# Turning an expert table in pieces of 1 MB, with another spread of the turns and eight PSUM banks

### What does this kernel compute?

```python
def peer_ffn(h, wq, subkeys, u_tab, v_tab):          # once per layer
    def chunk(xt):
        q = (xt @ wq).reshape(PEER_CHUNK, PEER_HEADS, 2, PEER_HALF)
        sc = jnp.einsum('thpd,hpnd->thpn', q, subkeys)
        ...
        act = jax.nn.gelu(jnp.einsum('thkd,td->thk', u_tab[e], xt))
        return jnp.einsum('thk,thkd->td', g * act, v_tab[e])
```

### Which lines change?

Loads move 1 MB, a pair of two turns, into two buffers instead of 512 KB into four. The two halves of a pair are turned one after the other into one buffer of 1 MB (two instead of three of 512 KB), and four DMAs of 256 KB store it. The transpose now reads every fourth column and writes 256 neighbouring elements for a row, where it read squares of neighbouring columns before. The turns of a level go from 4 to 3, those behind the levels from 8 to 10, those of the opening of attention from 2 to 4, and those of each burst in the output stage from 4 to 6. A stage has eight banks unless told otherwise, six before. `Lsum` takes a part of `mixT` instead of a tensor of its own.

```diff
-TURN_PROJECT, TURN_OPENING, TURN_SCORES, TURN_VALUES = 3, 2, 2, 1
-TURN_GRAMS, TURN_LEVEL, TURN_CHUNKS, TURN_OUT = 1, 4, 8, 4
+TURN_PROJECT, TURN_OPENING, TURN_SCORES, TURN_VALUES = 3, 4, 2, 1
+TURN_GRAMS, TURN_LEVEL, TURN_CHUNKS, TURN_OUT = 1, 3, 10, 6
 
 SLOTS = 4
 PIECE = 2048
@@ -246,7 +246,7 @@
     pass
 
 
-ROWS_IN, ROWS_OUT = 4, 3
+ROWS_IN, ROWS_OUT = 2, 2
 SQUARE = 32
 QUADS = P // SQUARE
 
@@ -254,36 +254,37 @@
 def rows_buffers(c, l, ctx):
 
     r = Rows()
-    r.whole = ctx.enter_context(c.nc.sbuf_tensor(f"rows{l}", [P, ROWS_IN + ROWS_OUT, D], F32))
+    r.whole = ctx.enter_context(c.nc.sbuf_tensor(f"rows{l}", [P, ROWS_IN + ROWS_OUT, PIECE], F32))
     r.came_in, r.turned = r.whole[:, 0:ROWS_IN, :], r.whole[:, ROWS_IN:ROWS_IN + ROWS_OUT, :]
     r.first, r.end = l * NK, (l + 1) * NK
     r.by_dve = r.by_sp = r.first
     c.rows = r
 
 
-def rows_load(c, eng, m):
-
-    j = m % NK
-    eng.dma_start(c.rows.came_in[:, m % ROWS_IN, :], c.dram["u"][m // NK, j // 2, :, (j % 2) * D:(j % 2 + 1) * D]).then_inc(
-        c.rows_came[m % ROWS_IN], 16)
+def rows_load(c, eng, n):
+
+    eng.dma_start(c.rows.came_in[:, n % ROWS_IN, :], c.dram["u"][2 * n // NK, n % (NK // 2)]).then_inc(c.rows_came[n % ROWS_IN], 16)
 
 
 def rows_begin(c, eng):
 
-    for m in range(c.rows.first, c.rows.first + ROWS_IN):
-        rows_load(c, eng, m)
+    for n in range(c.rows.first // 2, c.rows.first // 2 + ROWS_IN):
+        rows_load(c, eng, n)
 
 
 def rows_turn(c, dve, count):
+
 
 
     r = c.rows
     for m in range(r.by_dve, min(r.by_dve + count, r.end)):
-        dve.wait_ge(c.rows_came[m % ROWS_IN], 16 * (m // ROWS_IN + 1))
-        if m >= ROWS_OUT:
-            dve.wait_ge(c.rows_kept[m % ROWS_OUT], 16 * QUADS * (m // ROWS_OUT))
-        out = r.turned[:, m % ROWS_OUT, :].rearrange("p (e k n) -> p k e n", e=QUADS, k=KD)
-        came = r.came_in[:, m % ROWS_IN, :].rearrange("p (k e n) -> p k e n", e=QUADS, k=KD)
+        n, half = divmod(m, 2)
+        if half == 0:
+            dve.wait_ge(c.rows_came[n % ROWS_IN], 16 * (n // ROWS_IN + 1))
+            if n >= ROWS_OUT:
+                dve.wait_ge(c.rows_kept[n % ROWS_OUT], 16 * QUADS * (n // ROWS_OUT))
+        out = r.turned[:, n % ROWS_OUT, :].rearrange("p (e w k f) -> p w k e f", e=QUADS, w=2, k=KD)[:, half]
+        came = r.came_in[:, n % ROWS_IN, half * D:(half + 1) * D].rearrange("p (k i e) -> p k e i", e=QUADS, k=KD)
         c.nc.vector.transpose(out, came).then_inc(c.rows_turned, 1)
     r.by_dve = min(r.by_dve + count, r.end)
 
@@ -292,21 +293,22 @@
 
 
     r = c.rows
-    for m in range(r.by_sp, min(r.by_sp + count, r.end)):
-        sp.wait_ge(c.rows_turned, m + 1)
-        turned = r.turned[:, m % ROWS_OUT, :].rearrange("p (e n) -> p e n", e=QUADS)
-        kept = c.u_rows[m // 2, :, m % 2, :].rearrange("(e i) (q n) -> q i e n", e=QUADS, q=QUADS)
+    end = min(r.by_sp + count, r.end)
+    for n in range(r.by_sp // 2, end // 2):
+        sp.wait_ge(c.rows_turned, 2 * n + 2)
+        turned = r.turned[:, n % ROWS_OUT, :].rearrange("p (e f) -> p e f", f=D // QUADS)
+        kept = c.u_rows[n].rearrange("i w (q f) -> q (i w) f", q=QUADS)
         for q in range(QUADS):
-            sp.dma_start(kept[q], turned[q * SQUARE:(q + 1) * SQUARE]).then_inc(c.rows_kept[m % ROWS_OUT], 16)
-        if m + ROWS_IN < r.end:
-            rows_load(c, sp, m + ROWS_IN)
-    r.by_sp = min(r.by_sp + count, r.end)
+            sp.dma_start(kept[q], turned[q * SQUARE:(q + 1) * SQUARE]).then_inc(c.rows_kept[n % ROWS_OUT], 16)
+        if 2 * (n + ROWS_IN) < r.end:
+            rows_load(c, sp, n + ROWS_IN)
+    r.by_sp = end
 
 
 def rows_end(c, sp):
 
     for i in range(ROWS_OUT):
-        sp.wait_ge(c.rows_kept[i], 16 * QUADS * len(range(i, c.rows.end, ROWS_OUT)))
+        sp.wait_ge(c.rows_kept[i], 16 * QUADS * len(range(i, c.rows.end // 2, ROWS_OUT)))
 
 
 def begin(c):
@@ -403,7 +405,7 @@
 class Stage:
 
 
-    def __init__(self, c, ctx, name, turns, semaphores, banks=6):
+    def __init__(self, c, ctx, name, turns, semaphores, banks=8):
         self.nc, self.ctx, self.name = c.nc, ctx, name
         self.steps = Turns(turns, banks)
         self.bank = [ctx.enter_context(c.nc.psum_tensor(f"{name}_bank{i}", [P, 512], F32)) for i in range(banks)]
@@ -858,7 +860,7 @@
         one_ka = s.sb("one_ka", [P, 2])
         v_tok = s.sb("v_tok", [P, TILES, 2 * P])
         gate, kk, kdsum, y = (s.sb(n, [P, 2, TOK]) for n in ("gate", "kk", "kdsum", "y"))
-        Lsum, kd = s.sb("Lsum", [P, 2, TOK]), s.sb("kd", [P, 2, TOK])
+        Lsum, kd = mixT[:, 4:6, :], s.sb("kd", [P, 2, TOK])
         rate1 = s.sb("rate1", [P, 2, TOK])
 
         AR0 = c.hT[:, 0:4, :].rearrange("p (g w) n -> p g w n", g=2)
```

### Where does the old version spend its time?

How to read it: one execution, slowest core, us unless ns; L and a number is a source line. 1 busy time by engine, 2 the same in 40 slices (tenths; PEclk the granted TensorE clock), 3 DMA queues, 4 the chain that set the end, 5 groups by cost and what they waited for, 6 DMA issues and landing times. The chain is left out here.

```text
span 3687.0 us, 32815 instructions
## 1 busy us (share of the span) xinstructions
PE 2644.4 (72%) x10294; PEld 1502.0 (41%) x10294; DVE 2189.8 (59%) x4600; ACT 674.5 (18%) x1888; POOL 1591.9 (43%) x1578
## 2 busy tenths in 40 slices
PE   4755876756778888888758557758467777777775
PEld 2743766652222333333228447757322222222221
DVE  1567676798644444444455776667985444444445
ACT  1313111211111111111122221113111111111111
POOL 0010000007777777777720100000277777777774
PEclk7866887879999999999979568878799999999998
DMA  9886967729999999999979857974399999999996
GB/s 351 316 280 182 306 214 262 226 92 359 376 407 406 411 411 410 410 410 409 409 292 339 272 175 246 293 250 143 147 352 394 409 409 409 409 407 407 409 407 270
DMA packets 434046, 1206.40 MB, mean 327 GB/s; under 512 B 51658, under 2 KB 185290, under 8 KB 421842
## 3 DMA queue, kind: packets, MB, share of 16 engines
q0 software_dynamic: 221184, 805.40, 55.4%
q1 hardware_dynamic: 210516, 390.41, 31.4%
q10 hardware_dynamic: 2176, 8.49, 0.6%
HBM read 1061.47 MB, written 142.64 MB: 327 GB/s over the span
## 5 line engine op out<-in xcount | busy, mean ns | idle before, releaser
L1858 PE MATMUL acc<-exp_v_in,exp_diag 128*128 128x512 f32 x3072 | 1520.9, 626 | 541.9 <-ACT exp_diag L1827 499.8
L1727 DVE CUSTOM_DVE_ANT_0 exp_u_in<-exp_u_in,h_tok 128x1024 f32<-128x1024 f32 x768 | 940.4, 1225 | 977.3 <-DMA exp_u_in<-u_rows,exp_eid 975.7
L1682 POOL DMA_INDIRECT exp_u_in<-u_rows,exp_eid x768 | 758.5, 988 | 1293.6 <-DVE exp_eid L1802 1032.8
L1858 PEld LDWEIGHTS acc<-exp_v_in,exp_diag 128*128 128x128 f32 x3072 | 542.8, 194 | 1508.5 <-DMA exp_v_in<-in_v,exp_eid 950.4
L1682 POOL DMA_INDIRECT exp_v_in<-in_v,exp_eid x768 | 795.0, 1035 | 234.2 <-issue 167.1
L287 DVE STREAM_TRANSPOSE rows<-rows 128x1024 f32<-128x1024 f32 x256 | 312.4, 1234 | 261.9 <-DMA u_rows<-rows 242.3
L1836 ACT ACTIVATE exp_gel<-exp_dot 128x2 f32<-128x2 f32 x384 | 78.1, 203 | 1706.3 <-DVE exp_dot L1727 1706.3
L1827 ACT ACTIVATE exp_diag<-ident,exp_w 128x128 f32<-128x128 f32 x768 | 260.0, 386 | 0.3
L547 PE MATMUL project_bank<-project_hs,project_ws 128*128 128x384 f32 x960 | 177.6, 347 | 34.7 <-DVE project_hs L535 22.3
L547 PEld LDWEIGHTS project_bank<-project_hs,project_ws 128*128 128x128 f32 x960 | 174.7, 197 | 37.6 <-DVE project_hs L535 22.9
L653 POOL TENSOR_TENSOR att_conv_z<-pT 128x768 f32<-128x768 f32 x2 | 3.6, 1809 | 397.9 <-POOLq L104 397.9
(11 more groups left out here) (294 smaller groups left out, 2529.3 us busy)
## 6 DMA issues: line engine op xcount, KB each, us to landing
u_rows<-rows SPq DMA_DIRECT2D x1024, 128.0 KB, 4.5
rows<-in_u SPq DMA_DIRECT2D x252, 512.0 KB, 6.0
ring<-in_w_ada SPq DMA_DIRECT2D x48, 1024.0 KB, 8.0
ring<-in_w_in SPq DMA_DIRECT2D x20, 1024.0 KB, 9.2
ring<-in_wq SPq DMA_DIRECT2D x16, 1024.0 KB, 6.3
exp_u_in<-u_rows,exp_eid POOLq DMA_INDIRECT x768, 7.9
exp_v_in<-in_v,exp_eid POOLq DMA_INDIRECT x768, 7.9
ring<-in_w_out SPq DMA_DIRECT2D x8, 1024.0 KB, 8.0
```

Source lines behind the costliest of these rows:

```text
L1682: nc.gpsimd.indirect_dma_start(into, None, rows, bass.IndirectOffsetOnAxis(eid[:, t, k:k + 1], 0)).then_inc(landed, 16)
L1727: V.tensor_tensor_reduce(u_of(n), u_of(n), h_tok[:, t, :], 1.0, 0.0, ALU.mult, ALU.add, dot[:, j % 8, n % G:n % G + 1]).then_inc(S["dots"], 1)
L1858: ins = nc.tensor.matmul(acc[2 * t + h][:, :], diag[:, n % DIAGS, :], v_of(n)[:, 512 * h:512 * h + 512], start=(k == 0), stop=(k == ST - 1))
```

### What were the times without the change?

| | |
|---|---|
| time, median of 3 runs | 3710.78 us (3703.74 to 3725.74) |
| the profiled execution: its time, its span | 3689.13 us, 3687.0 us |
| PE busy | 2644.4 us, 72% |
| VectorE (DVE) busy | 2189.8 us, 59% |
| GpSimd (POOL) busy | 1591.9 us, 43% |
| ScalarE (ACT) busy | 674.5 us, 18% |
| DMA over the span | 327 GB/s |

### What did the forecast say?

VectorE's turning was taken to bound the kernel outside the expert loops. Moved turns (12 us net) and cheaper turns (25 us), with coarser buffers and banks unsized, gave about 37 us: 3710.8 - 37 = 3674 us, range 3605 to 3735.

### Faster or slower?

New time over old: 1.0674, so slower.

The changed kernel takes 3958.29 us (median of 4 runs, 3951.74 to 3983.04), the kernel before 3710.65 us: a ratio of 1.0674, 95% interval 1.0615 to 1.0732. It is slower by 6.7%, about 248 us.

What follows compares the result with a forecast made beforehand.

Steps and rivals of the forecast that it cites:

- eats a part: Input buffers: a 1 MB load waits until both halves are turned, taking an unsized part of the 25 us gain.
- The gain from fewer, larger DMAs: Saturated stretches: whole pieces halve SyncE's issues, so a turn costs about 0.1 us less, 25 us over 256 turns.
- the strongest way to the other side: Transpose on VectorE: reading every fourth element might make each turn 0.25 us longer, adding 64 us, giving 3738 us.
- The moved turns: Levels save 64 us; bursts behind them take back 25 us, attention openings 9, output stage 18: net 12 us saved.
- the banks: Levels: two more banks give a little back, unsized, since PE already runs ahead of VectorE there.
- The estimate of 2.2 us for a turn: Attention openings and output-stage bursts: each added turn costs 2.2 us, estimated between full (1.25 us) and drained (about 3.1 us) buffers.
- the time is set by VectorE's turns and its waits for their DMAs: Outside the expert loops: VectorE lags for the turning, 312.4 us of turns plus 242.3 us waiting for earlier turns' stores.

### Why was the prediction wrong?

The prediction was 3674 us, faster by 37 us; the kernel became slower by 248 us, 3958 us. (A turn is the transpose of 512 KB of the table on VectorE, with its load and its stores; a pair of turns is a piece of 1 MB. A burst is a run of turns with next to nothing between them, as behind the levels of the inverse.)

Taken one after the other, the parts of the change cost this: new counts and banks alone 7 us, which is within the noise (3703.7 to 3710.5 us), whole pieces 152 us (to 3862.1 us), the strided read 96 us (to 3958.3 us). That is 255 us; the 248 us are measured against 3710.7 us, to which the kernel before came when it was timed beside the changed one.

**The main cause is the way round of the input buffers, which whole pieces made longer.** A load of 1 MB could go out only when both halves of its buffer had been turned and SyncE had issued the four stores of that pair. With the strided read taken out of the changed kernel, one way round took 14.9 us for the two turns of a buffer, and with two buffers a turn in a burst cost 3.7 us instead of 3.1 us, while the DMA engines fell from 1.00 to 0.95 busy; that kernel took 3862 us, 4.1% (about 152 us) more than the kernel before with the new counts and banks alone (3710.5 us). With the load also issued ahead of the stores, and nothing else changed, it took 3761.8 us: 100 of the 152 us came back, and a turn in a burst cost 3.2 us. With the loads cut in halves instead, the first of them issued ahead of the stores, 108 us came back. The prediction did name this step (a 1 MB load waits until both halves are turned), but said that it "eats a part" of a gain of 25 us and never put a time on it. That is the step that failed: a step put at less than 25 us cost about 100 us.

**The gain from fewer, larger DMAs, 25 us, was not there.** The prediction expected half as many issues on SyncE, and a turn 0.1 us cheaper. There are half as many, but the median issue of a store went from 0.47 us to 0.80 us and that of a load from 0.49 us to 1.26 us, so that a pair costs SyncE 4 x 0.80 + 1.26 = 4.5 us instead of 2 x (4 x 0.47 + 0.49) = 4.7 us. In one block this time now stands between the end of a pair's turning and its next load.

**The strided read made a turn longer by three times what was allowed for it.** The prediction named the read of every fourth column as the strongest way to the other side and gave it 0.25 us a turn, 64 us in all, but left it out of the sum. A turn became 0.75 us longer, 191 us of VectorE in all. What that costs hangs on what VectorE would have done otherwise: in the kernel before, the strided read alone gave 3751.8 us, 48 us more (39 to 72 by the interval), since the wait for stores fell from 242 to 110 us; with whole pieces it cost 96 us (3958.3 against 3862.1 us), as the longer turn there lies on the way round of a buffer that is too slow already: 17.2 us with it, 14.9 us without. The load ahead of the stores was not tried with the strided read in place.

**The moved turns: right in the levels, too small elsewhere.** The prediction took 64 us off the levels and gave 52 us back, a net gain of 12 us: 25 in the bursts behind the levels, 9 in attention, 18 in the output stage. With the new counts and banks alone the levels came 10.1 us apart instead of 13.2, as said, yet the kernel took 3710.5 us against 3703.7 us (ratio 1.0017, 0.9996 to 1.0037). So 64 + 7 us came back, 3.5 us for each of the 20 turns (3.1 to 3.9 by the interval), if the banks give nothing. The estimate of 2.2 us for a turn in the opening and output stages, between full and drained buffers, was too low: in the traces the output stages are 26 us longer for eight turns more, 3.3 us each, and the attention stages 11 us longer for four, 2.7 us each; the rwkv stages are 27 us shorter, where 64 - 25 = 39 us were expected. The likely reason, not tested by itself, is that the DMA engines have the same bytes to move, so that a turn moved to another stage takes its transfer time along. The eight banks were not tried alone.

**What was right:** ahead of the expert loops the time is set by VectorE's turns and its waits for their DMAs. The two together follow the time in every kernel, within 25 us:

| kernel | turns, us | waits for their DMAs, us | sum against before | time against before |
|---|---|---|---|---|
| before | 312 | 242 | | |
| changed | 504 | 322 | +271 | +248 |
| changed, neighbouring columns | 306 | 403 | +154 | +158 |
| that, load ahead of the stores | 305 | 292 | +42 | +56 |
| that, loads in halves instead | 311 | 279 | +35 | +49 |
| before, every fourth column | 508 | 110 | +63 | +48 |
| before, new counts and banks | 313 | 244 | +2 | +7 |

**Open:** some 50 us between the kernel with the load ahead of the stores and the one with the new counts alone, about as much as its longer waits for stores (48 us), and the 26 us in the expert loops of the profiled executions.

### What carries over to other kernels?

When a ring of buffers is made coarser at the same size, work out its way round: consume the whole piece, issue everything that stands ahead of the refill, let the refill land; divide by the pieces in the ring, and compare with what the DMA engines need. Issue the refill first and the stores after it, for the refill needs only the input buffer. And a stage that waits for DMA can hide slower engine work, while work moved out of one such stage can cost in the others all that it saved.

### What did the runs show of the hardware?

- A transpose of 128x1024 fp32 takes 1.20 to 1.22 us when it reads neighbouring elements or every second one (8 bytes apart), and 1.97 to 1.99 us when it reads every fourth (16 bytes apart). Whether it writes squares or 256 neighbouring elements made no difference (1.22 and 1.20 us, 1.99 and 1.97 us). The Trainium skill, "SBUF — State Buffer", section "Door 1: The DMA port swizzle", in the note on cachelines, says that SBUF has lines of 16 bytes and that two hits in a line are needed for full bandwidth. These runs agree: at 8 bytes two reads in a row share a line, at 16 bytes none do. The same note gives four fp32 as how far one can stride for free; read as a step of four elements this is not what was measured (1.97 against 1.22 us), and the measurement decides.
- SyncE needs longer to issue a larger DMA: a store of 128 KB in runs of 1 KB took 0.47 us in the median and 0.30 us at the least, one of 256 KB in the same runs 0.80 us and 0.55 us. Fewer DMAs for the same bytes did not free the issuing engine. But the size is not all: a load of 1 MB took 1.26 us in the median when it was issued behind four stores, and 0.33 us ahead of them. The lines give the least, the median and the longest in ns, of the kernel before, the changed one, and the one with neighbouring columns and the load ahead of the stores:

```profile
L300 SPq DMA_DIRECT2D u_rows<-rows x1024: 302/466/1631, 126.0 to 2541.4; - x171
L267 SPq DMA_DIRECT2D rows<-in_u x252: 333/485/1497, 128.7 to 2531.0; - x126
...
L302 SPq DMA_DIRECT2D u_rows<-rows x512: 549/802/1974, 131.5 to 2823.3; - x171
L266 SPq DMA_DIRECT2D rows<-in_u x126: 333/1258/1865, 135.1 to 2808.5; - x126
...
L304 SPq DMA_DIRECT2D u_rows<-rows x512: 549/896/2261, 130.2 to 2613.8; - x171
L266 SPq DMA_DIRECT2D rows<-in_u x126: 327/334/2233, 129.8 to 2596.8; - x126
```
